# A hybrid decoder layer on eight cores: transfers and transposes reordered in the front, in the rounds and behind them

## The chip, the cores and the metric

One Trainium2 chip, eight cores, one program on all of them. Each core computes one prompt (2048 tokens) and 16 sample sequences of 8 tokens; no core talks to another. The metric is the device time in microseconds of the slowest core; several executions are timed and the median is given. All times of the profile below are of core 2, the slowest of the profiled execution.

## What is computed

One decoder layer. For every token: RMSNorm with a shift and a scale that come from a conditioning vector, a product with `w_in` into six parts (q, f, i, g, u, v), a gated linear recurrence over the tokens (from q, f, i, g) beside a spatial gate inside chunks of 128 tokens (from u, v), a product with `w_out`, a gated residual; then a second norm, a SwiGLU block and a second residual.

```python
mod = (jax.nn.silu(c) @ w_ada + b_ada)[:, None, :]
sh1, sc1, g1, sh2, sc2, g2 = jnp.split(mod, 6, axis=-1)
h = rmsnorm(x, norm_pre_mix) * (1.0 + sc1) + sh1
z = h @ w_in
zq, zf, zi, zg, zu, zv = jnp.split(z, [...], axis=-1)
oa, s_new = hgrn2_mixer(zq, zf, zi, zg, lb, gnorm_w, s0)
ob, v_rows = chunk_mlp_mixer(zu, zv, ln_v_g, ln_v_b, w_spatial, b_spatial)
m = jnp.concatenate([oa, ob], axis=-1) @ w_out
x = x + g1 * rmsnorm(m, norm_post_mix)
h2 = rmsnorm(x, norm_pre_ffn) * (1.0 + sc2) + sh2
f = (jax.nn.silu(h2 @ w_gate) * (h2 @ w_up)) @ w_down
x = x + g2 * rmsnorm(f, norm_post_ffn)
```

In `hgrn2_mixer` the keys are scaled by decay factors that are running products of the forget gate; `v_rows`, the normed values of the last chunk, and the recurrent states are outputs too.

## The kernel before

The five engines run five programs written out by hand (`pe_program`, `act_program`, `dve_program`, `pool_program`, `sp_program`), each a fixed order of instructions. They meet only at semaphores: `Ev` makes one with a list of keys, `.at(key)` raises it, `.by(key)` is the value to wait for. So an instruction that waits holds up all that stands behind it in its engine's program. TensorE's order is made by `pe_order` (L104 on); the other programs follow the same loops.

Tiles of 128 tokens are numbered 1 to 16 (prompt) and 0 (samples); a group is four tiles. The stages:

- **The front.** SP loads the x of group 1 of the prompt (norm "0" in the code), POOL loads the first third of `w_ada` and `w_in` (cast from float32 to bf16 on the way: two pairs of heads for f and q, L1556, then the columns I, V, U, G, L1559). TensorE transposes x, makes the modulation (`ada`), and computes f, q, then zi, zv, zu of tiles 1 to 4; transposes group 2's x (norm "1"), and computes zg. POOL runs `second_half` and `decay_k` per head, and per tile 1 to 4 `value_rstd` and `value_gain` (L1580 and around); between these it issues the quarters 0 to 4 of the rest of `w_ada` (`load_quarter`, L1398) and `w_out` (L1580), and makes the keys of tile 1 (`keys(1)`, L1478 and L1479). SP waits for `ada`, loads `w_spatial`, the LayerNorm gain and, when that has landed, its bias (L1737), waits for tile 1's zi, loads norm "1"'s x (L1671), transposes the keys of tile 1 by DMA (`keys_transposed`, L1711), waits for tile 1's zg, loads the first residual rows and, after the transposes of norm "1", norm "2"'s x.
- **The rounds**, R = 8 to 24 (`of_round`, L96). Round R has one head of a group (f, q), one tile's projections (zv, zi, zg, zu), the recurrence of tile m = R-7 (`sc`, `spt`, `ds`, `o`) and the output product `wo` of tile x = R-8. `o` ends in DVE's `gated_outputs` (L1157), SP transposes the result by DMA (`mixed_transposed`, L1718: oab to oabT), and `wo` of the next round reads it. SP's program of a round: wait until the earlier x1 rows are stored, load the next x rows (L1722), `mixed_transposed(m)`, `keys_transposed(m+1)`, load a group's x in every fourth round (L1671), store the x1 rows (L1727). In rounds 8 and 12 ScalarE takes the squares of the next norm's x (`norm_squares`, L719) between its other copies. In round 9 TensorE spreads a gate (`gs`, 0), ScalarE copies it to Gbc (L872), and the first `wo` follows.
- **Rounds 19 to 22.** Tile 16's `v_rows` are stored from Pi (`o_vp`, L1750); round 20's reciprocal (L1101) overwrites Pi. The second norm of tiles 5 to 8 goes in pairs, ("B", 0) and ("B", 1): `load_pair` (L1680) on SP, squares on ScalarE, `scale` and `shift` (L1027, L1036) on DVE, `pair_transposed` (L1690) on SP. From round 21 on TensorE interleaves gate/up units (`gu`, u0 to u3 in round 21) with the sample sequences (`seq`), which need masked keys (`mask_keys`, L1233), a bf16 copy of a state (`sequence` on ScalarE, L854) and DVE's updates (L1241, L1245). DVE's `product` (L1254) frees the banks of a unit.
- **Behind the rounds** (`REST`): the other gate/up units, and between them by `AFTER_UNIT` the samples' last steps: `wo(0)` after unit 6, then its squares, residual, and the second norm of the samples ("S2"). Then the down products, and the same for the second half of the tokens.

Of the kernel before, what the change touches and what calls it, by code (L numbers as in the profile page):

```python
# [49 lines left out]
              6: [("wo", 0)], 10: [("gs", 3)], 11: [("tS", "S2", 0), ("tS", "S2", 1)]}  # L50
# [53 lines left out]
def pe_order():  # L104
# [8 lines left out]
    for R in ROUNDS:  # L113
# [16 lines left out]
        if v is not None:  # L130
            out.append(("zv", v))
        if m is not None:
            out += [("ds", m), ("o", m)]
        if R == 9:
            out += [("gs", 0), ("q",) + gh]
# [38 lines left out]
def build_nc():  # L174
# [17 lines left out]
    with ExitStack() as es:  # L192
# [119 lines left out]
        l_vecs = Ev("ld_vecs", [0], 16); l_c = Ev("ld_c", [0], 16); l_ws = Ev("ld_ws", [0], 16); l_ln = Ev("ld_ln", [0, 1], 16)  # L312
# [386 lines left out]
        def act_program(e):  # L699
# [215 lines left out]
            for R in ROUNDS:  # L915
# [11 lines left out]
                if v is not None:  # L927
                    spatial_values(v)
                    key_factor(*gh)
                if m is not None:  # L930
                    output_squares(m)
# [5 lines left out]
                if R == 9:  # L937
                    gate_spread(0)
# [31 lines left out]
            for n, u in enumerate(REST):  # L970
# [11 lines left out]
                elif n == 6:  # L982
# [3 lines left out]
                elif n == 9:  # L986
                    gate_wide(3)
                    norm_squares("S2")
                elif n == 10:
                    gate_spread(3)  # L990
            for n, i in enumerate(DOWN[0]):
# [10 lines left out]
        def dve_program(e):  # L1002
# [268 lines left out]
            e.wait_ge(*l_ln.all())  # L1271
# [18 lines left out]
            for R in ROUNDS:  # L1290
# [13 lines left out]
                if R == 21:  # L1304
                    mask_keys(0)
                    product(units[0])
                    value_rows(0)
# [28 lines left out]
                if v is not None:  # L1336
# [7 lines left out]
                    if R == 20:  # L1344
                        scale(("B", 0))
                        shift(("B", 0))
# [6 lines left out]
            for n, u in enumerate(REST):  # L1353
# [8 lines left out]
                if n == 7:  # L1362
# [4 lines left out]
                if n == 10:  # L1367
                    scale("S2")
                if n == 11:
# [13 lines left out]
        def pool_program(e):  # L1383
# [112 lines left out]
            def value_gain(i):  # L1496
# [3 lines left out]
                if i == 1:  # L1500
                    e.wait_ge(*l_ln.all())
# [64 lines left out]
            for k in (I_, V_, U_, G_):  # L1566
                load_cols(k)
            for h in range(4):
                second_half(1, h)
                decay_k(1, h)  # L1570
            for i in (1, 2, 3, 4):
# [4 lines left out]
                if i < 3:  # L1576
                    load_quarter(2 * i - 2)
                    load_quarter(2 * i - 1)
                elif i == 3:
                    e.dma_start(out=wO[:].rearrange("p (k n) -> p k n", k=4), in_=w_out.rearrange("p (k n) -> p k n", k=4)).then_inc(*l_wo.at(0))  # L1580
                else:
                    load_quarter(4)
                if i == 3:
                    keys(1)
            for R in ROUNDS:
# [19 lines left out]
                if R == 20:  # L1605
                    keys(0)
                    norm_rstd(("B", 0))
                    blocks_upto(UP_FIRST[R])
# [288 lines left out]
```

## Time and profile before

| | us |
|---|---|
| median of the runs (lowest 933.3) | 933.8 |
| the profiled execution | 937.39 |
| its span on core 2, first to last instruction | 935.8 |
| spans of the eight cores | 917.6 to 935.8 |
| TensorE's mean granted clock on core 2, share of full | 0.953 |

In the profiled execution TensorE is busy for 821.4 us (88%) of the span, VectorE for 420.2 (45%), GpSimd for 364.5 (39%), ScalarE for 296.3 (32%). Read it from TensorE: its idle time is 114 us, nearly all of it before 540 us, so the question for each edit is which wait of TensorE it ends and what ends next.

### The profile page before, as it was taken

How to read it: one execution, taken by the hardware profiler on the slowest of the kernel's cores; microseconds unless marked ns; L12 is line 12 of the kernel's file. 1: busy time of each engine (PE TensorE's matmuls, PEld its weight loads, DVE VectorE, ACT ScalarE, POOL GpSimd, SP SyncE). 2: the span in 40 equal slices, each digit the busy share in tenths (PEclk: the TensorE clock that was granted, in tenths of full speed). 3: DMA queues.
4: the chain of work that ended last, by engine and by line, in shares of the span. 5: the costliest groups of instructions: out<-in, count | busy, mean ns of one | idle time of the engine just before them, and what ended most of it. 6: DMA issues, size and time to landing. Idle time of an engine off the chain costs nothing.

```text
span 935.8 us, 15198 instructions; the slowest of 8 cores (917.6 to 935.8 us)
## 1 busy us (share of the span) xinstructions
PE 821.4 (88%) x4804; PEld 414.1 (44%) x4804; DVE 420.2 (45%) x632; ACT 296.3 (32%) x614; POOL 364.5 (39%) x454
## 2 busy tenths in 40 slices
PE   0498648895989989779998999999999999999995
PEld 0443424453454455434444444444455555554442
DVE  1175356886688987776551422133322222221111
ACT  2252534454357557233323311123121111110111
POOL 3112524676567876635332541134411111002232
PEclk9898879999899999789999999999999999999998
DMA  8999594569455236789979498746554444401332
GB/s 176 167 167 202 82 223 70 110 127 189 100 129 182 75 107 147 141 244 238 240 186 163 81 163 151 136 131 207 157 91 68 68 69 68 68 1 46 114 111 90
DMA packets 80798, 123.68 MB, mean 132 GB/s; under 512 B 44353, under 2 KB 44481, under 8 KB 80082
## 3 DMA queue, kind: packets, MB, share of 16 engines
q0 software_dynamic: 20528, 49.82, 34.0%
q1 hardware_dynamic: 60194, 72.90, 27.8%
q8 instruction: 42, 0.69, 0.3%
q14 instruction: 34, 0.28, 0.1%
HBM read 139.86 MB, written 22.81 MB: 174 GB/s over the span
## 4 chain that ended last, share of the span: by engine, by line
PE 60%; DMA 19%; DVE 9%; issue 5%; POOL 3%; ACT 2%; SPq 1%; DVEq 0%; POOLq 0%; ACTq 0%
PE pp L459 39%; PE pp L624 17%; DMA xa<-xp 5%; DMA wI<-w_in 4%; DMA oabT<-oab 3%; PE pp L490 2%; DMA ktok<-kf 2%; DVE Pi L1101 2%; DMA x1d<-xr 2%; DVE xa L1031 1%; DMA Gbc<-s 1%; DVE Sst L1147 1%; DMA o_vp<-Pi 1%; ACT junk L719 1%; DMA o_ss<-Gbc 1%
## 5 line engine op out<-in xcount | busy, mean ns | idle before, releaser
L459 PE MATMUL pp<-hT,qk 128*128 128x512 bf16 x880 | 199.5, 382 | 2.6 <-DVE Gbc L1245 1.7
L459 PEld LDWEIGHTS pp<-hT,qk 128*128 128x128 bf16 x880 | 85.2, 98 | 101.1 <-issue 6.6
L719 ACT ACTIVATE junk<-pp 128x128 bf16<-128x128 f32 (+2 forms) x103 | 53.7, 522 | 220.5 <-PE pp L624 134.0
L459 PE MATMUL pp<-wI,hT 128*128 128x512 bf16 x512 | 118.0, 385 | 5.6 <-DVE qk L1118 2.3
L1209 DVE SCALAR_TENSOR_TENSOR mt<-pp,rm,Gbc 128x1024 f32<-128x1024 f32 x33 | 41.3, 1250 | 116.7 <-POOL rm L1412 116.7
L1515 POOL TENSOR_TENSOR xr<-mt,xr 128x1024 f32<-128x1024 f32 x33 | 80.4, 2438 | 33.4 <-DVE mt L1209 28.6
L1254 DVE TENSOR_TENSOR wI<-Pi,pp 128x512 bf16<-128x512 f32 x45 | 30.9, 687 | 125.0 <-ACT Pi L883 125.0
L459 PE MATMUL pp<-wO,oabT 128*128 128x512 bf16 x272 | 70.2, 418 | 17.1 <-DMA oabT<-oab 13.1
L459 PEld LDWEIGHTS pp<-wI,hT 128*128 128x128 bf16 x512 | 50.3, 99 | 69.2 <-issue 13.2
L1254 DVE TENSOR_TENSOR wI<-Pb,pp 128x512 bf16<-128x512 f32 x43 | 29.5, 687 | 106.7 <-ACT Pb L883 106.7
L883 ACT ACTIVATE Pi<-pp 128x512 f32<-128x512 f32 (+1 forms) x55 | 29.7, 540 | 128.6 <-PE pp L459 128.6
L1551 POOL DMA_DIRECT2D qk<-w_gate x33 | 18.6, 565 | 132.5 <-PE pp L459 132.5
L624 PE MATMUL pp<-vx,wI 128*128 128x512 bf16 x288 | 67.4, 379 | 0.0
L1410 POOL TENSOR_SCALAR rm<-ssm 128x1 f32<-128x1 f32 x33 | 9.7, 294 | 148.0 <-ACT junk L719 147.3
L490 PE MATMUL pp<-hT,wI 128*128 128x512 bf16 x256 | 64.6, 403 | 0.9 <-DVE vx L1165 0.9
L883 ACT ACTIVATE Pb<-pp 128x512 f32<-128x512 f32 (+1 forms) x55 | 29.0, 527 | 113.8 <-PE pp L459 113.8
L624 PE MATMUL pp<-wO,wI 128*128 128x512 bf16 x256 | 60.5, 379 | 0.0
L1101 DVE RECIPROCAL Pi<-Pb 128x512 f32<-128x512 f32 x17 | 56.8, 3344 | 4.1 <-DMA o_vp<-Pi 4.1
L648 PE MATMUL pp<-ident,xa 128*128 128x128 f32 x160 | 27.2, 325 | 34.2 <-DVE xa L1031 26.7
L459 PEld LDWEIGHTS pp<-wO,oabT 128*128 128x128 bf16 x272 | 28.0, 106 | 53.6 <-issue 30.0
L719 ACT ACTIVATE junk<-xa 128x1024 bf16<-128x1024 f32 x32 | 33.7, 1054 | 31.9 <-DMA xa<-xp 29.1
L624 PEld LDWEIGHTS pp<-vx,wI 128*128 128x128 bf16 x288 | 28.2, 98 | 34.0
(257 smaller groups left out, 1253.2 us busy)
## 6 DMA issues: line engine op xcount, KB each, us to landing
x1d<-xr SPq DMA_DIRECT2D x17, 512.0 KB, 4.9
xr<-x1d SPq DMA_DIRECT2D x17, 512.0 KB, 3.8
qk<-w_gate POOLq DMA_DIRECT2D x33, 256.0 KB, 6.0
xa<-xp SPq DMA_DIRECT2D x16, 512.0 KB, 19.8
xr<-xp SPq DMA_DIRECT2D x16, 512.0 KB, 5.5
xa<-x1d SPq DMA_DIRECT2D x16, 512.0 KB, 5.2
yp<-xr SPq DMA_DIRECT2D x16, 512.0 KB, 2.7
qk<-w_up POOLq DMA_DIRECT2D x22, 256.0 KB, 7.0
```

Of the source, the lines that this page charges most:

```text
L459: i_ = e.matmul(out, lhsT=lhs(kc), rhs=rhs(kc), start=(kc == 0), stop=(kc == 7))
L490: i_ = e.matmul(out, lhsT=head_w(kind, h, kc), rhs=hT[:, buf_of(g), kc, :], start=(kc == 0), stop=(kc == 7))
L624: i_ = e.matmul(pr[:, half * 512:(half + 1) * 512], lhsT=act_at(j, part, c0, 128), rhs=wd_at[j][:, half * 512:(half + 1) * 512], start=(j ...
L648: i_ = e.transpose(out=out[:, t * 128:(t + 1) * 128], in_=xa[:, t, c * 128:(c + 1) * 128], identity=ident[:])
L719: e.activation(out=junk[:, 0:n], in_=src, func=AF.Square, scale=scale, accum_out=acc).then_inc(*out_ev[0].at(out_ev[1]))
L883: e.activation(out=tf[n % 2][:, 0:w], in_=bank(fills["gu", u][0][0])[:, 0:w], func=AF.Silu).then_inc(*e_si.at(u))
L1101: e.reciprocal(out=Pi[:], in_=Pb[:]).then_inc(*e_Pi.at((g, h)))
L1209: e.scalar_tensor_tensor(out=mt[:], in0=pr[:, :], scalar=rm[:, 0:1], in1=Gbc[:, smp, :], op0=ALU.mult, op1=ALU.mult).then_inc(*e_mt.at((ki ...
L1254: e.tensor_tensor(out=act_at(u[1], u[2], 0, n), in0=tf[k % 2][:, 0:n], in1=bank(fills["gu", u][0][1])[:, 0:n], op=ALU.mult).then_inc(*e_ac ...
L1410: e.tensor_scalar(out=out, in0=src, scalar1=EPS, scalar2=None, op0=ALU.add).then_inc(*e_pe.at(k))
L1515: e.tensor_tensor(out=xr[:, b, :], in0=mt[:], in1=xr[:, b, :], op=ALU.add).then_inc(*(e_x1 if kind == "m" else e_y).at(i))
L1551: e.dma_start(out=ring[k % NRING], in_=(w_gate if w == "gate" else w_up)[j]).then_inc(*l_blk[k % NRING].at((sg_, j, w)))
```

## The change

Front: POOL issues quarters 0 to 3, `w_out` and quarter 4 at once, behind the columns of `w_in` (after both `ada` products), and makes the keys of tile 1 right after the last `decay_k`. SP starts `w_spatial` and the two LayerNorm rows after the first `ada` product instead of the second, issues the two rows without a wait between them (each has a semaphore of its own), loads norm "1"'s x after the last transpose of norm "0" instead of after tile 1's zi, and no longer waits for zg. Rounds: in round 9 the gate's spread and its copy stand ahead of `ds`, `o` and the output squares; below round 20 SP issues the two transposes ahead of the wait for the x1 store and the x load; `o_vp` is issued in round 19; in round 20 POOL does value_rstd and value_gain ahead of ("B", 0)'s rstd and eight block loads; DVE does ("B", 0)'s scale and shift in round 21, behind `mask_keys(0)` and `value_rows(0)` and ahead of the first `product`; SP's `pair_transposed(("B", 0))` and `load_pair(("B", 1))` move from round 20 to round 21, behind that round's transposes. Behind the rounds: `wo(0)` and what follows it one unit later, "S2" two units later.

```diff
-              6: [("wo", 0)], 10: [("gs", 3)], 11: [("tS", "S2", 0), ("tS", "S2", 1)]}
+              7: [("wo", 0)], 10: [("gs", 3)], 13: [("tS", "S2", 0), ("tS", "S2", 1)]}
...
@@ pe_order
+        if R == 9:
+            out.append(("gs", 0))
         if m is not None:
             out += [("ds", m), ("o", m)]
         if R == 9:
-            out += [("gs", 0), ("q",) + gh]
+            out.append(("q",) + gh)
...
@@ act_program, rounds
+                if R == 9:
+                    gate_spread(0)
                 if m is not None:
                     output_squares(m)
...
                 if m is not None:
                     state_copy(m)
-                if R == 9:
-                    gate_spread(0)
...
@@ dve_program, rounds
                 if R == 21:
                     mask_keys(0)
+                    value_rows(0)
+                    scale(("B", 0))
+                    shift(("B", 0))
                     product(units[0])
-                    value_rows(0)
...
                     normed_values(v)
-                    if R == 20:
-                        scale(("B", 0))
-                        shift(("B", 0))
...
@@ pool_program, front
+            e.wait_ge(*e_ada.by(0))
+            for n in range(4):
+                load_quarter(n)
+            e.dma_start(out=wO[:].rearrange("p (k n) -> p k n", k=4), in_=w_out.rearrange("p (k n) -> p k n", k=4)).then_inc(*l_wo.at(0))
+            load_quarter(4)
             for h in range(4):
                 second_half(1, h)
                 decay_k(1, h)
+            keys(1)
             for i in (1, 2, 3, 4):
                 if i == 2:
                     norm_rstd("1")
                 value_rstd(i)
                 value_gain(i)
-                if i < 3:
-                    load_quarter(2 * i - 2)
-                    load_quarter(2 * i - 1)
-                elif i == 3:
-                    e.dma_start(out=wO[:].rearrange("p (k n) -> p k n", k=4), in_=w_out.rearrange("p (k n) -> p k n", k=4)).then_inc(*l_wo.at(0))
-                else:
-                    load_quarter(4)
-                if i == 3:
-                    keys(1)
...
                 if R == 20:
                     keys(0)
-                    norm_rstd(("B", 0))
-                    blocks_upto(UP_FIRST[R])
                 if v is not None:
                     value_rstd(v)
                     value_gain(v)
+                if R == 20:
+                    norm_rstd(("B", 0))
+                    blocks_upto(UP_FIRST[R])
...
@@ sp_program, front
-            e.wait_ge(*e_ada.by(0))
+            e.wait_ge(*e_ada.by(1))
             e.dma_start(out=wsraw, in_=wspat).then_inc(*l_ws.at(0))
             for k, (dst, row) in enumerate(((lng, R_LNG), (lnb, R_LNB))):
-                if k == 1:
-                    e.wait_ge(*l_ln.by(0))
...
-            e.wait_ge(*e_zi.by(1))
+            e.wait_ge(*e_trc.by(("0", 7)))
             load_group("1")
             keys_transposed(1)
-            e.wait_ge(*e_zg.by(1))
             load_x("x", 1)
...
@@ sp_program, rounds
-                if R == 20:
-                    e.wait_ge(*e_vr.by(16))
-                    e.dma_start(out=o_vp, in_=vrows[16][:]).then_inc(*s_v.at(16))
...
+                if R < 20:
+                    if m is not None:
+                        mixed_transposed(m)
+                    keys_transposed(R - 6)
                 if x is not None and x > 1:
                     e.wait_ge(*x1_stored(x - 1))
                     load_x("x", x + 1 if x < 16 else 0)
                 for j in SEQ_AT.get(R, [])[0:1]:
                     store_s0(j)
-                if m is not None:
+                if m is not None and R >= 20:
                     mixed_transposed(m)
-                if R < 23:
+                if 20 <= R < 23:
                     keys_transposed(R - 6)
...
                 if R == 20:
                     keys_transposed(0)
+                if R == 21:
                     pair_transposed(("B", 0))
                     load_pair(("B", 1))
...
                     load_pair(("B", 0))
+                if R == 19:
+                    e.wait_ge(*e_vr.by(16))
+                    e.dma_start(out=o_vp, in_=vrows[16][:]).then_inc(*s_v.at(16))
                 if x is not None:
                     store_x1(x)
```

## Rows read from the trace of the kernel before

**Rows 1.** Waits of TensorE: total us, times, longest us.

```profile
PE pp L459 <- DMA oabT<-oab: 13.1, 4, 9.6
PE pp L527 <- DMA ktok<-kf: 11.8, 1, 11.8
PE pp L560 <- DVE p2b L1233: 4.0, 1, 4.0
```

**Rows 2.** The chain that ended last: start us, us, what.

```profile
67.03 27.04 DMA xa<-xp
...
111.82 20.21 DMA ktok<-kf
...
209.81 14.91 DMA x1d<-xr
225.77 8.17 DMA oabT<-oab
...
364.95 7.30 DMA o_vp<-Pi
...
496.86 15.42 DMA oabT<-oab
```

**Rows 3.** Stretches: us, busy PE, PEld, DVE, ACT, POOL, clock, DMA share, GB/s.

```profile
40.30:96.20 55.90, 45.87 (x250) 22.51 (x250) 31.01 (x36) 23.47 (x40) 11.28 (x15) 0.87 0.97 175
96.20:104.00 7.80, 5.39 (x27) 4.63 (x28) 4.07 (x7) 4.70 (x8) 2.89 (x5) 0.56 0.00 0
104.00:141.70 37.70, 22.50 (x139) 11.06 (x138) 16.88 (x33) 15.27 (x32) 15.80 (x21) 0.82 0.96 190
...
105.00:110.00 5.00, 4.47 (x21) 2.08 (x22) 1.28 (x4) 3.13 (x6) 3.04 (x6) 1.00 0.74 121
```

**Rows 4.** SP's issues in order of time, norm "2"'s x in the front.

```profile
114.75 11.21 SPq L1671 DMA_DIRECT2D xa<-xp  x4
```

**Rows 5.** ScalarE in order of time, end of round 8.

```profile
141.80 1.06 ACT L719 ACTIVATE junk<-xa 128x1024 bf16<-128x1024 f32 x1 [0.34 <-DMA xa<-xp]
...
142.86 0.58 ACT L812 ACTIVATE vx<-pp 128x512 bf16<-128x512 f32 x1
```

**Rows 6.** TensorE in order of time: the first, the fifth and the sixth `wo`.

```profile
154.24 5.29 PE L459 MATMUL pp<-wO,oabT 128*128 128x512 bf16 x16 [4.06 <-ACT Gbc L872]
...
234.08 6.32 PE L459 MATMUL pp<-wO,oabT 128*128 128x512 bf16 x16 [9.55 <-DMA oabT<-oab]
...
252.70 3.61 PE L459 MATMUL pp<-wO,oabT 128*128 128x512 bf16 x16
```

**Rows 7.** VectorE in order of time: `gated_outputs(5)` in round 12.

```profile
219.32 1.12 DVE L1157 SCALAR_TENSOR_TENSOR oab<-pp,ro,vx 128x128 bf16<-128x128 f32 x4
```

**Rows 8.** VectorE in order of time, rounds 20 and 21.

```profile
372.34 3.35 DVE L1101 RECIPROCAL Pi<-Pb 128x512 f32<-128x512 f32 x1 [4.14 <-DMA o_vp<-Pi]
...
384.69 3.49 DVE L1027 SCALAR_TENSOR_TENSOR xa<-xa,rp 128x1024 f32<-128x1024 f32 x2
388.10 4.50 DVE L1036 TENSOR_TENSOR xa<-xa 128x1024 bf16<-128x1024 f32 x2
...
413.75 0.68 DVE L1254 TENSOR_TENSOR wI<-Pi,pp 128x512 bf16<-128x512 f32 x1
```

**Rows 9.** TensorE in order of time: u1 in round 21, first unit of round 22.

```profile
395.87 5.67 PE L459 MATMUL pp<-hT,qk 128*128 128x512 bf16 x16
...
422.82 1.46 PE L459 MATMUL pp<-hT,qk 128*128 128x512 bf16 x6 [0.46 <-DMA hT<-xa]
```

**Rows 10.** SP's issues in order of time, rounds 20 and 21.

```profile
394.92 1.83 SPq L1680 DMA_DIRECT2D xa<-x1d  x2
...
405.25 1.46 SPq L1718 DMA_TRANSPOSE oabT<-oab  x1
```

**Rows 11.** SP's transfers on xa, 390 to 400 us: issue to landing.

```profile
DMA to landing us min/median/max: 3.1/4.8/6.6
```

**Rows 12.** ScalarE in order of time: squares of ("B", 1), first half.

```profile
402.24 1.05 ACT L719 ACTIVATE junk<-xa 128x1024 bf16<-128x1024 f32 x1
```

**Rows 13.** TensorE in order of time: `wo(0)` behind the rounds.

```profile
512.42 5.30 PE L459 MATMUL pp<-wO,oabT 128*128 128x512 bf16 x16 [2.75 <-DMA oabT<-oab]
```

More of the change, by code:

```diff
@@ L311, in build_nc @@
         e_gx = Ev("act_gwide", (1, 3)); e_gs = Ev("pe_gspread", range(4)); e_gbc = Ev("act_gbc", range(4))
-        l_vecs = Ev("ld_vecs", [0], 16); l_c = Ev("ld_c", [0], 16); l_ws = Ev("ld_ws", [0], 16); l_ln = Ev("ld_ln", [0, 1], 16)
+        l_vecs = Ev("ld_vecs", [0], 16); l_c = Ev("ld_c", [0], 16); l_ws = Ev("ld_ws", [0], 16); l_ln = [Ev("ld_ln%d" % k, [0], 16) for k in range(2)]
         l_ada = [Ev("ld_ada%d" % sec, range(2), 16) for sec in range(2)]
@@ L981, in act_program @@
                     gate_spread(2)
-                elif n == 6:
+                elif n == 7:
                     out_square("m", 0)
@@ L987, in act_program @@
                     gate_wide(3)
-                    norm_squares("S2")
                 elif n == 10:
                     gate_spread(3)
+                elif n == 11:
+                    norm_squares("S2")
             for n, i in enumerate(DOWN[0]):
@@ L1270, in dve_program @@
             e.wait_ge(*e_suD.by("rs"))
-            e.wait_ge(*l_ln.all())
+            e.wait_ge(*l_ln[1].by(0))
             for h in range(4):
@@ L1361, in dve_program @@
                     gated_outputs(0)
-                if n == 7:
+                if n == 8:
                     post_norm("m", 0)
@@ L1366, in dve_program @@
                     shift(("C", 0))
-                if n == 10:
+                if n == 12:
                     scale("S2")
-                if n == 11:
+                if n == 13:
                     sample_gain("S2")
@@ L1500, in value_gain @@
                 if i == 1:
-                    e.wait_ge(*l_ln.all())
+                    e.wait_ge(*l_ln[0].by(0))
                 e.tensor_tensor(out=vln(i), in0=gv[:], in1=lng[:], op=ALU.mult).then_inc(*e_vl.at(i))
@@ L1637, in pool_program @@
                     output_rstd(0)
-                if n == 6:
+                if n == 7:
                     out_rstd("m", 0)
@@ L1642, in pool_program @@
                     norm_rstd(("C", 0))
-                if n == 9:
+                if n == 11:
                     norm_rstd("S2")
-                if n == 11:
+                if n == 13:
                     sample_shift("S2")
@@ L1731, in sp_program @@
             load_group("0")
-            e.wait_ge(*e_ada.by(0))
+            e.wait_ge(*e_ada.by(1))
             e.dma_start(out=wsraw, in_=wspat).then_inc(*l_ws.at(0))
             for k, (dst, row) in enumerate(((lng, R_LNG), (lnb, R_LNB))):
-                if k == 1:
-                    e.wait_ge(*l_ln.by(0))
-                e.dma_start(out=dst[:], in_=bass.AP(vecs.tensor, row * 128, [[0, 128], [1, 512]])).then_inc(*l_ln.at(k))
-            e.wait_ge(*e_zi.by(1))
+                e.dma_start(out=dst[:], in_=bass.AP(vecs.tensor, row * 128, [[0, 128], [1, 512]])).then_inc(*l_ln[k].at(0))
+            e.wait_ge(*e_trc.by(("0", 7)))
             load_group("1")
             keys_transposed(1)
-            e.wait_ge(*e_zg.by(1))
             load_x("x", 1)
```

## The prediction

> **What bounds the kernel now.** I read the page's busy shares first: TensorE works 88% of the span and no other engine half of it, so TensorE's idle time is what can be won. Of its 114 us, the wait view names the ones this change touches: 13.1 us for the transposed mixer outputs (oabT), 11.8 us for the first transposed keys (ktok), 4.0 us for the first masked keys (p2b) [rows 1]. I then read the chain that ended last, because those waits end in transfers. It shows transfers that are slow for where they stand, not for their size: norm "1"'s last x tile 27.0 us, ktok 20.2 us, an x1 store 14.9 us with the oabT behind it, `o_vp` 7.3 us, the samples' oabT 15.4 us [rows 2]. Last I read windows over the front, for the DMA engines: their share is 0.97 from 40.3 to 96.2 us, 0.00 from 96.2 to 104.0, 0.96 from 104.0 to 141.7 [rows 3]. So the front has two bounds: TensorE's waits, and a stream of transfers with one hole of 7.8 us.
>
> The sum is made against this execution (937.4 us, 935.8 of it the span). It stands 3.6 us over the median of the runs, and I carry the difference in us over to the median, 933.8.
>
> **The front.** On TensorE's side the edits take away nearly everything: with `keys(1)` right after the last `decay_k`, ktok is issued some 30 us before the 111.8 us of [rows 2], and norm "1"'s x starts after the last transpose of norm "0" (near 47 us) instead of at 67.0 us [rows 2]. On that account `ds(1)` would come some 20 us earlier: 11.8 us of ktok [rows 1], about 6 of the wait ahead of norm "1"'s transposes, 2 to 3 of the value chain, from which POOL's issues and keys are gone. But the transfers do not shrink. The two loaded stretches are 55.9 + 37.7 = 93.6 us, and the second starts thin (0.74 in its first filled 5 us [rows 3]), which I count as 2 us. Laid end to end from 40.3 us they end near 132, not 141.7: 9.6 us won. What ends last there is norm "2"'s x, and ScalarE takes its squares inside round 8, ahead of the copies that free TensorE's banks: the last square starts at 141.80 us just as the last tile lands, the gate copy follows at 142.86 [rows 5]. So the next late thing is this square, at 132. From it to the first `wo` I count the square and the copy (1.06 + 0.58 [rows 5]), two groups of 8 matmuls at half of the 3.61 us of a full-clock `wo` [rows 6], the gate's spread, `ds` and `o`, about 2 us: 7.2 us, so `wo(1)` at 139.3 instead of 154.24. The 4.06 us wait for Gbc ahead of it [rows 6] is inside this, since its copy now stands ahead of the output squares. Front with round 9: **15 us off**. Bounds: 20 us if norm "2"'s x does not hold; 8 us if the x rows are served later in the mixture. The other cost is I, V and U: x that was loaded behind them now shares with them, and TensorE should wait about 4 us longer for I near 62 us; it lies ahead of the bound and costs nothing more while that bound holds.
>
> POOL's issues at 42 to 46 us lie in a gap in which POOL waits for the first scan; cost nothing there. (What it costs if they block is the third rival.)
>
> **Rounds below 20.** The oabT of tile 5 is ready when `gated_outputs(5)` ends, 219.32 + 1.12 = 220.4 us [rows 7], but is issued at 225.77, since SP waits for the x1 store issued at 209.81 and landed 14.9 us later [rows 2]. With transposes first it is issued at 220.5. It still stands in SP's queue behind that store and behind one x load that has moved ahead of it, so I let it land near 228 instead of 233.9. `wo(5)` waits 9.55 us now and then runs at half clock, 6.32 us where 3.61 is the price at full clock [rows 6]. I take 5.9 us of the wait and 1 of the clock: **7 us off**. Bounds 3 and 11. In the other rounds SP's wait is no bound of TensorE; the x loads come up to 11 us later in a round but are needed in the next. No cost.
>
> **Rounds 19 to 22.** Two edits against each other. `o_vp`, issued when its rows are ready (362.3 us) rather than at 364.95 after an x1 store, should land near 370 instead of 372.3, so the reciprocal that waits 4.14 us for it [rows 8] starts 2 us earlier, with what follows; and `mask_keys(0)` no longer stands behind 3.49 + 4.50 us of scale and shift [rows 8]. But those 8 us now stand ahead of the first `product`, which frees the banks of u1. I work it out: masked keys at 382.5 (their transpose lands then), value rows to 384.7, scale and shift to about 391, product to 391.7. So u1 starts near 391.9 instead of 395.87 [rows 9]: 4 us won. What is late next is ("B", 1). Its load was issued at 394.92 [rows 10]; now it stands on SP behind `mixed_transposed(14)`, which waits for `gated_outputs(14)` near 397, and behind one more transpose and ("B", 0)'s own two. That is 403 to 404.5 for the issue and, with 3.1 to 6.6 us to land [rows 11], 408 to 410 for the data. ScalarE takes these squares at 402.24 today [rows 12] and in program order ahead of the next sequence's state copy and the silu of u2. So TensorE gets a new wait of about 9 us at `seq(2)`, and the product that ends today at 414.4 [rows 8] ends near 420. Round 22's first unit, today at 422.82 [rows 9], I put at 428: **5 us lost**. Bounds: 1 us won (the data lands after 3.1 us, scale and shift at the speed of ("B", 1)'s) to 9 lost.
>
> **Behind the rounds.** `wo(0)` waits 2.75 us and then takes 5.30 us at half clock instead of 3.61 [rows 13, 6]. One more unit in front of it is 3.5 us of work, more than the wait: **4.5 us off** (2.75 + 1.7). Bounds 2 and 5. "S2" has dozens of us of slack before its units.
>
> **Sum:** -15 - 7 + 5 - 4.5 = -21.5 us: 916 for the profiled kind of execution, **912** as a median.
>
> **The rivals.** *First, the new wait in round 21 stays hidden, and the front is not held by norm "2".* Then round 21 costs nothing and the front gives 20: -20 - 7 - 4.5 = -31.5, 902 us. For it: the ring of SP is empty at that time, and the 6.6 us [rows 11] was a load behind transposes. Against it: the order of SP's program is plain. *Second, the weights crowd out SP's transfers.* ktok took 20.2 us when it was issued behind `w_out` [rows 2], and norm "2"'s four x issues took 11.2 us [rows 4], that is, SP stood there with a full queue. With five quarters and `w_out` queued early, `w_out`'s large packets meet norm "2"'s x and the transposes behind it, which end where they end today but for some 6 us; the store in round 12 stays as slow: -7 - 3 + 5 - 3 = -8, 926 us. The Trainium skill, DMA: Bandwidth & Descriptors, section "Queues, rings and completion order", says that an engine takes turns between queues packet by packet; by it a queue's speed hangs on the size of the other's packets, which is this rival, and ktok's 20.2 us behind `w_out` agree with it. *Third, on the other side: POOL stands still in its issues.* Its six transfers come when seven of `w_in` are still out. SP's row shows what a full queue does: issues of about 0.5 us become 5 [rows 4]. If POOL is held until the last columns have landed (near 86.7 us), `second_half` of the first head starts 33 us late, and with it the chain that ends in `decay_k` and the scores: `ds(1)` about 17 us later than today; less 5 us of Gbc, 7, 4.5, plus 5: +6, 940 us; over +2% only with more. It turns to a loss from a hold past some 80 us. Against it: ten transfers were out at once near 32 us and POOL's issues took 0.6 to 1.0 us. *Fourth, nothing of it is on the path:* the DMA stream decides alone and only `wo(0)` and Gbc gain: 928 us.
>
> **How the numbers follow.** Forecast 0.50, first rival 0.18, second 0.20, third 0.05, fourth 0.07. A difference of 2% (18.7 us, 915.1) is about what a measurement of this kernel can tell from no change. Faster by more: of the forecast's own range (904 to 921) 0.37, plus the first rival 0.18, plus 0.02 of the second: 0.57. Slower by more: the third rival's upper end and the unforeseen, 0.05. Within: 0.38. The range takes the sums of the good and the bad bounds short of their ends: 899 to 926.
>
> **What would show it.** Right: ktok's wait on TensorE gone; DMA share over 0.9 without a hole from 40 to about 130 us; a wait of some 8 us in round 8 or 9 ended by ScalarE, whose squares wait for norm "2"'s x; `wo(5)`'s wait at 3 to 4 us; a new wait at `seq(2)` behind ScalarE's state copy (L854), itself behind the squares of ("B", 1); none before `wo(0)`. Wrong: POOL's issues near 44 us much over 1 us each, or no hole closed.

## The result and the profile after the change

The changed kernel takes 926.57 us (median) beside 933.8: ratio 0.9924, 95% interval 0.9896 to 0.9951. The prediction said 912 us with a range of 899 to 926, so the time lies 0.6 us above the range, and of the 21.5 us forecast a third came. The profiled execution took 925.69 us, span 924.1 on core 5 (905.6 to 924.1 over the cores).

First the waits of TensorE, as in [rows 1]: total us, times, longest us.

```profile
PE pp L556 <- ACT hSb L856: 17.5, 3, 11.7
PE pp L461 <- DMA oabT<-oab: 16.3, 5, 7.5
```

The wait for the first transposed keys (11.8 us) and the one for the masked keys (4.0 us) are gone; oabT costs 16.3 us instead of 13.1, and at the top stands the wait for ScalarE's copy of a sample state, which was 2.3 us before. TensorE in order of time shows where each falls (start us, us, what, and in brackets the idle time before it):

```profile
133.93 3.61 PE L461 MATMUL pp<-wO,oabT 128*128 128x512 bf16 x16
...
204.94 3.61 PE L461 MATMUL pp<-wO,oabT 128*128 128x512 bf16 x16 [3.21 <-DMA oabT<-oab]
...
353.35 5.27 PE L461 MATMUL pp<-wO,oabT 128*128 128x512 bf16 x16 [7.47 <-DMA oabT<-oab]
...
365.20 1.02 PE L461 MATMUL pp<-hT,qk 128*128 128x512 bf16 x4 [2.13 <-DVE wI L1257]
...
384.90 0.25 PE L556 MATMUL pp<-qkS,hSb 128*128 128x8 bf16 x4 [11.67 <-ACT hSb L856]
...
504.16 3.61 PE L461 MATMUL pp<-wO,oabT 128*128 128x512 bf16 x16 [2.61 <-DMA oabT<-oab]
...
524.05 1.89 PE L461 MATMUL pp<-hT,qk 128*128 128x512 bf16 x8 [1.59 <-DVE wI L1257]
```

The first `wo` starts at 133.93 instead of 154.24, without the 4.06 us for Gbc; the fifth waits 3.21 us instead of 9.55 [rows 6]. Then a `wo` in round 21 waits 7.47 us and runs at 5.27 us where 3.61 is the price; seq(2) waits 11.67; and `wo(0)` still waits 2.61 us [rows 13].

One core's rows are not enough, since the slowest core is another one after the change. So I cut each core's profile at four marks that every version has (the starts of the first, twelfth, fifteenth and sixteenth `wo` in order of time) and took the median of the eight cores for each stretch:

| us | first `wo` starts | 1st to 12th | 12th to 15th | 16th to end |
|---|---|---|---|---|
| before | 151.1 | 202.0 | 76.4 | 474.3 |
| after | 134.1 | 197.3 | 88.0 | 474.6 |
| forecast by the terms of the sum | -15 | -7 | +5 | -4.5 |
| measured | -17.0 | -4.7 | +11.6 | +0.4 |

The rounds from 20 on gave back most of what the front had won. Where nothing in it was changed, a stretch repeats within 3.6 us from version to version, so the runs below are read by them first and by the time second.

### The profile page after: what moved, and what is told of

It is laid out like the page before. It is cut to its first block, busy times and chain, and to the rows that moved or that the text cites. A ratio compares the mean times of both kernels' runs of the same rounds, so it can differ in the third digit from the quotient of the medians.

```text
span 924.1 us, 15197 instructions; the slowest of 8 cores (905.6 to 924.1 us)
## 1 busy us (share of the span) xinstructions
PE 816.1 (88%) x4804; PEld 412.6 (45%) x4804; DVE 415.0 (45%) x632; ACT 295.8 (32%) x614; POOL 359.8 (39%) x454
## 4 chain that ended last, share of the span: by engine, by line
PE 66%; DMA 16%; DVE 9%; issue 4%; ACT 2%; SPq 1%; POOL 1%; DVEq 0%; ACTq 0%; POOLq 0%
PE pp L461 43%; PE pp L626 17%; DMA xa<-xp 5%; DMA wI<-w_in 4%; DMA oabT<-oab 4%; PE pp L492 3%; DMA Gbc<-s 2%; DVE Pi L1104 1%; DVE xa L1034 1%; PE pp L650 1%; DVE Sst L1150 1%; DVE oab L1160 1%; DVE Pb L1082 1%; DMA hT<-xa 1%; ACT junk L721 1%
## 5 line engine op out<-in xcount | busy, mean ns | idle before, releaser
L461 PE MATMUL pp<-wO,oabT 128*128 128x512 bf16 x272 | 64.8, 394 | 16.3 <-DMA oabT<-oab 16.3
L461 PE MATMUL pp<-hT,tb 128*128 128x512 bf16 x176 | 43.3, 391 | 1.4 <-DVE wI L1257 0.9
```

The costliest lines, as they stand in the source:

```text
L461: i_ = e.matmul(out, lhsT=lhs(kc), rhs=rhs(kc), start=(kc == 0), stop=(kc == 7))
```

## The experiments

Each ratio is against the kernel before, run beside it on the same chip. The medians of the eight cores:

| run | first `wo` | 1st to 12th | 12th to 15th | 16th to end | ratio, 95% interval |
|---|---|---|---|---|---|
| changed again (e5) | 136.3 | 197.2 | 88.5 | 476.2 | 0.9940, 0.9915 to 0.9965 |
| e6 front undone | 151.4 | 198.8 | 86.7 | 474.2 | 1.0094, 1.0060 to 1.0128 |
| e7 transposes first, alone | 152.1 | 197.7 | 77.2 | 475.6 | 0.9976, 0.9954 to 0.9998 |
| e1 ("B", 0) first on SP | 136.7 | 195.3 | 78.3 | 474.8 | 0.9784, 0.9724 to 0.9843 |
| e14 squares later | 136.1 | 198.2 | 84.5 | 474.0 | 0.9907, 0.9874 to 0.9940 |
| e3 rounds 20, 21 undone | 135.4 | 197.8 | 79.6 | 475.2 | 0.9782, 0.9688 to 0.9877 |
| e9 o_vp late | 136.5 | 197.5 | 87.7 | 476.3 | 0.9908, 0.9878 to 0.9938 |
| e13 rounds 19 to 21 undone | 135.6 | 197.1 | 77.5 | 476.3 | 0.9822, 0.9770 to 0.9874 |
| e2 weights later | 136.9 | 198.6 | 87.4 | 476.6 | 0.9863, 0.9803 to 0.9922 |
| e11 weights held | 136.3 | 198.7 | 88.2 | 471.9 | 0.9851, 0.9806 to 0.9896 |
| e4 behind the rounds undone | 137.6 | 198.3 | 87.4 | 475.3 | 0.9887, 0.9850 to 0.9924 |
| e10 behind the rounds, alone | 152.0 | 200.4 | 76.8 | 474.0 | 1.0018, 0.9973 to 1.0063 |
| e8 four mends | 137.1 | 197.1 | 79.6 | 474.0 | 0.9810, 0.9782 to 0.9838 |
| e12 first unit early | 136.3 | 198.2 | 78.2 | 474.0 | 0.9787, 0.9741 to 0.9833 |
| e15 both mends | 137.7 | 197.6 | 78.8 | 472.0 | 0.9815, 0.9765 to 0.9865 |

**The control**, the changed kernel unaltered:

> The changed kernel once more, unaltered, beside the runs that follow: 925 to 928 us, ratio near 0.992; TensorE's waits of rounds 20 and 21 near 7 and 11.5 us again.

930.97 us is over the expected times, but the kernel before took 937.93 us beside it, so the ratio is near the first one. TensorE's two waits are 4.25 and 12.22 us on the slowest core here.

### The front and the transposes below round 20

e6 puts the front's part of POOL's and SP's programs and round 9 back:

```diff
-            e.wait_ge(*e_ada.by(0))
-            for n in range(4):
-                load_quarter(n)
...
-            e.wait_ge(*e_trc.by(("0", 7)))
...
+            e.wait_ge(*e_zi.by(1))
             load_group("1")
             keys_transposed(1)
+            e.wait_ge(*e_zg.by(1))
```

> The changed kernel with the edits of the front and of round 9 undone; rounds and what follows as changed. Theory (the front gave about 17 us, and the rounds from 20 on lost about 12): the first wo starts near 151 us on the cores' median instead of 134, and the time is 940 to 944 us, slower than the kernel before. Rival (the transfers alone set the front's end, so its edits gave 5 us or less): 929 to 932 us.

947.33 us is over the 940 to 944 expected, but the kernel before stood some 4 us higher too (937.93): with the front as before the rest of the change is a loss of 0.9%. Against the control, run in the same series, the front is worth 1.0094 - 0.9940 = 1.54%, 14.4 us, and the first `wo` moves by 15.1. The rival is out.

e7 makes the transposes the first thing of a round in the kernel before:

```diff
+                if R < 20:
+                    if m is not None:
+                        mixed_transposed(m)
+                    keys_transposed(R - 6)
                 if x is not None and x > 1:
                     e.wait_ge(*x1_stored(x - 1))
...
-                if m is not None:
+                if m is not None and R >= 20:
                     mixed_transposed(m)
-                if R < 23:
+                if 20 <= R < 23:
                     keys_transposed(R - 6)
```

> The kernel before with one edit: below round 20 SP issues the two transposes ahead of the wait for the x1 store and the x load. Theory (worth the wait in round 12 and no more): wo of tile 5 waits 2 to 4 us on the slow cores instead of 9.6, the medians of the cores at the sixth wo come 4 us earlier, 928 to 930 us. Rival (that wait was one core's bad luck, which the other cores do not have): under 2 us, 932 to 934 us.

The fifth `wo` waits 2.6 us on the cores' median instead of 5.9. From the first to the twelfth `wo` it is 197.7 us instead of 202.0, or of the 200.4 of e10, whose rounds are also those of the kernel before: 3 to 4 us on the median core, and 2.2 us in the time (interval 0.2 to 4.3). The mechanism is real, its size is between the two cases: the slow core of the profiled execution had more of that wait to lose than the others.

### Round 21: whose order makes the wait of 11.7 us

ScalarE in order of time in the changed kernel shows what its copy stood behind:

```profile
380.13 1.06 ACT L721 ACTIVATE junk<-xa 128x1024 bf16<-128x1024 f32 x1 [10.51 <-DMA xa<-x1d]
...
383.08 1.06 ACT L721 ACTIVATE junk<-xa 128x1024 bf16<-128x1024 f32 x1 [1.80 <-DMA xa<-x1d]
...
384.14 0.61 ACT L856 ACTIVATE hSb<-gv 128x512 bf16<-128x512 f32 x1
```

Both halves of the squares of ("B", 1) wait for x, 12.3 us together, and the copy for seq(2) follows them at once. SP's issues tell why x is late:

```profile
359.92 0.37 SPq L1722 DMA_DIRECT2D xr<-xp  x1
367.06 0.34 SPq L1702 DMA_DIRECT2D o_ss<-Gbc  x1
370.12 1.22 SPq L1718 DMA_TRANSPOSE oabT<-oab  x1
...
372.82 2.56 SPq L1690 DMA_TRANSPOSE hT<-xa  x2
376.17 1.49 SPq L1680 DMA_DIRECT2D xa<-x1d  x2
```

VectorE has finished ("B", 0)'s shift at 363.1 (below), but SP first waits for a sample state (367.06) and for the round's mixer outputs (370.12). e1 moves two lines up:

```diff
+                if R == 21:
+                    pair_transposed(("B", 0))
+                    load_pair(("B", 1))
                 for j in SEQ_AT.get(R, [])[0:1]:
                     store_s0(j)
...
                 if R == 20:
                     keys_transposed(0)
-                if R == 21:
-                    pair_transposed(("B", 0))
-                    load_pair(("B", 1))
```

> The changed kernel, but in round 21 SP transposes ("B", 0) and loads ("B", 1) before it stores the first sample state and transposes the mixer outputs. Theory (SP's order in round 21 is what costs): the transposes are issued near 362 to 363 us instead of 372.8, the load near 366 instead of 376.2, so the squares of ("B", 1) end near 374; TensorE's wait at seq(2), 11.7 us in the changed kernel, falls under 3 us, and the first unit of round 22 starts 7 to 10 us earlier: 917 to 920 us. Rival (the data of ("B", 1) is not what seq(2) waits for, or round 22 has a later bound of its own): the wait stays over 8 us or comes back in round 22, and the time stays at 925 to 927 us.

919.46 us, ratio 0.9784, and the stretch falls from 88 to 78.3 us. On its slowest core the rows of SP and the wait are (SP's issues, then TensorE):

```profile
369.10 0.33 SPq L1722 DMA_DIRECT2D xr<-xp  x1
369.94 4.13 SPq L1690 DMA_TRANSPOSE hT<-xa  x2
375.37 2.71 SPq L1680 DMA_DIRECT2D xa<-x1d  x2
```

```profile
383.82 0.25 PE L556 MATMUL pp<-qkS,hSb 128*128 128x8 bf16 x4 [3.74 <-ACT hSb L856]
```

The transposes now follow the x load by 0.8 us. The wait is 3.74 us here and 0.66 to 6.06 on the eight cores (median 4.5), against 11.3 to 12.2 in the changed kernel. So it did not fall under 3 us as the theory said, but the stretch lies within 2 us of the kernel before (76.4): SP's order in that round makes the loss.

e14 leaves the data late and moves only ScalarE's squares one unit back:

```diff
-                        if u == units[1]:
+                        if u == units[2]:
                             norm_squares(("B", 1))
```

> The changed kernel with one edit: ScalarE takes the squares of ("B", 1) one unit later, behind the silu of the third unit. Theory (the wait at seq(2) is ScalarE's order: its state copy stands behind squares that wait for late data): the data come as late as now, the 11.7 us at seq(2) go, and what stays is a wait of 4 to 6 us one unit later, at seq(3), or ahead of the first unit of round 22; from the twelfth to the fifteenth wo 81 to 84 us, ratio 0.985 to 0.988. Rival (whatever waits for ("B", 1) gives the time back in full in round 22, whose first unit needs it): 87 to 88 us, ratio 0.992.

The stretch is 84.5 us, ratio 0.9907: 0.5 us beyond the theory's range and 2.5 us short of the rival's, while the ratio is nearer to the rival's and does not separate the run from the control. TensorE on the slowest core of that run, at seq(2) and seq(3):

```profile
378.96 0.25 PE L556 MATMUL pp<-qkS,hSb 128*128 128x8 bf16 x4
...
391.12 0.25 PE L556 MATMUL pp<-qkS,hSb 128*128 128x8 bf16 x4 [7.96 <-ACT hSb L856]
```

seq(2) no longer waits; seq(3), whose copy now stands behind the squares, waits 7.96 us (7.4 to 8.3 on the eight cores, more than the 4 to 6 expected). So ScalarE's order decides which step waits, and SP's order how long.

e3 undoes the moves of rounds 20 and 21 on all engines, e13 the early `o_vp` as well, e9 that alone:

```diff
                 if R == 21:
                     mask_keys(0)
+                    product(units[0])
                     value_rows(0)
-                    scale(("B", 0))
-                    shift(("B", 0))
-                    product(units[0])
...
+                    if R == 20:
+                        scale(("B", 0))
+                        shift(("B", 0))
...
                 if R == 20:
                     keys_transposed(0)
-                if R == 21:
                     pair_transposed(("B", 0))
                     load_pair(("B", 1))
```

> The changed kernel with the moves of rounds 20 and 21 undone (GpSimd's order in round 20, scale and shift of ("B", 0) back in round 20, its transposes and the load of ("B", 1) back in SP's round 20); the early o_vp stays. Theory (these moves cost about 9 us, the wait at seq(2), and won about 4, the masked keys): seq(2)'s wait of 11.7 us goes, waits of 3 to 5 us for the masked keys and the first products come back, the wait for the mixer outputs in round 20 stays near 7 us; 920 to 922 us. Rival (the loss of rounds 20 to 22 comes from the early o_vp and from transfers, not from these moves): 925 to 928 us.

> The changed kernel with every move of rounds 19 to 21 undone, the early o_vp too. Theory (the early o_vp, with its wait for the mixer outputs, makes the 3 us that were left): from the twelfth to the fifteenth wo 76 to 77 us as in the kernel before, the wait for the gate spread behind the reciprocal back at 4 to 5 us, the one for the mixer outputs of round 20 under 2 us; ratio 0.975 to 0.978. Rival (the rest comes with the earlier front, by which transfers meet that did not): 79 to 80 us as with the early o_vp, ratio 0.980.

```diff
+                if R == 20:
+                    e.wait_ge(*e_vr.by(16))
+                    e.dma_start(out=o_vp, in_=vrows[16][:]).then_inc(*s_v.at(16))
...
-                if R == 19:
-                    e.wait_ge(*e_vr.by(16))
-                    e.dma_start(out=o_vp, in_=vrows[16][:]).then_inc(*s_v.at(16))
```

> The changed kernel with o_vp issued at the head of round 20 as before; all else as changed. Theory (the early o_vp only trades the wait for the reciprocal, 4.6 us on TensorE, for the wait for the mixer outputs behind the same weights, 7.5 us): the first wait is back, the second falls to under 2 us, and the stretch from the twelfth to the fifteenth wo stays within 2 us of the changed kernel's 88 us: 925 to 931 us. Rival A (the early o_vp is worth the 2 us the prediction gave it): 2 us longer. Rival B (it costs the 4 us by which that stretch stays above the kernel before when the other moves are undone): 84 us, 4 us less in the time.

The stretch is 79.6 us in e3 and 77.5 in e13, where the kernel before has 76.4 and e7 77.2. So the moves of rounds 20 and 21 cost 8 to 9 us; the 2 us between e3 and e13 lie within the scatter. In e3 the wait at seq(2) is down to 1.9 us on all cores and the product waits are there (up to 2.1 and 4.4 us), but no wait for the masked keys: the one for oabT ahead of it, 4.3 to 11.0 us, covers them. e9 agrees with its theory, not with its rivals: undone alone, the early `o_vp` changes nothing (87.7 us). Its waits of rounds 20 and 21 on the slowest core, as in the first view:

```profile
PE pp L556 <- ACT hSb L856: 11.5, 1, 11.5
PE pp L590 <- DVE mt L1212: 6.8, 1, 6.8
```

The wait behind the reciprocal is back at 6.8 us, and the one for oabT has gone. The early `o_vp` trades one for the other. In the time e3 (0.9782) is as fast as e1 (0.9784): nothing shows that the moves of rounds 20 and 21 win anything, even in the order of e1.

### Transposes behind weights

The chain of the changed kernel has these pieces for the mixer outputs of tiles 5 and 13 and of the samples (start us, us):

```profile
198.12 6.68 DMA oabT<-oab
...
343.65 9.57 DMA oabT<-oab
...
485.30 18.73 DMA oabT<-oab
```

GpSimd's issues around the second and the third, in order of time:

```profile
334.10 0.64 POOL L1553 DMA_DIRECT2D qk<-w_gate  x1
...
336.30 0.57 POOL L1553 DMA_DIRECT2D qk<-w_gate  x1
...
482.67 0.62 POOL L1627 DMA_DIRECT2D qk<-w_down  x1
...
487.78 1.06 POOL L1627 DMA_DIRECT2D vx<-w_down  x2
```

Five weight blocks are queued from 334.10 on, and the transpose of round 20, issued as soon as its data were there, comes 7.3 us behind the last of them. Ten are queued from 482.67 on, around the third transpose. e2 leaves three of these for the next round:

```diff
-UP_LAST = {19: 5, 22: 14, 23: 18, 24: 22}
+UP_LAST = {19: 2, 22: 14, 23: 18, 24: 22}
```

> The changed kernel, but GpSimd issues two instead of five gate/up blocks in round 19; the other three come with round 20's, after the value gain. Theory (in round 20 the transposed mixer outputs land when the weights queued ahead of them have landed): the transpose issued at 343.7 us lands 3 to 5 us later instead of 9.6, TensorE's wait before wo of round 20, 7.5 us, falls to 2 to 3 us, and wo of round 21 comes 3 to 5 us earlier, unless the later blocks become a wait at the second unit; 922 us. Rival (the transpose is slow for the x rows and sample states ahead of it on SP's own queue): the landing takes 8 to 10 us as now, the wait stays near 7 us: 926 us.

The query on oabT in round 20 of e2 says:

```profile
who waited for it (us, times):
  PE pp L461: 1.7, 1
...
DMA to landing us min/median/max: 3.9/3.9/3.9
```

3.9 us to land instead of 9.57, a wait of 1.7 instead of 7.47: the theory is right about the transpose (3.2 to 4.4 us on the eight cores, where the changed kernel has 6.5 to 10.3). The time is 927.55 us and not the 922 expected, the stretch 87.4 us as before, because seq(2)'s wait is as long as ever (11.5 us on the slowest core), and because of VectorE:

```profile
349.30 6.40 DVE L1039 TENSOR_TENSOR xa<-xa 128x1024 bf16<-128x1024 f32 x2
```

```profile
349.97 2.40 POOL L1517 TENSOR_TENSOR xr<-mt,xr 128x1024 f32<-128x1024 f32 x1
352.28 1.20 POOL L1490 TENSOR_TENSOR oab<-mxb,vx 128x512 bf16<-128x512 f32 x1
```

The shift of ("B", 0) takes 6.40 us while GpSimd adds the residual and the gated mix, and the product that frees the next unit's banks comes behind it: TensorE waits 5.06 us there instead of 2.13. It is 6.40 or 6.41 us on all eight cores. In the changed kernel, with GpSimd idle or at tiny tiles, it takes 2.35 on all eight:

```profile
360.73 2.35 DVE L1039 TENSOR_TENSOR xa<-xa 128x1024 bf16<-128x1024 f32 x2
```

e11 makes the same test behind the rounds: GpSimd holds its loads until the samples' outputs have landed.

```diff
                 if n == 1:
                     output_rstd(0)
+                if n == 2:
+                    e.wait_ge(*l_oT.by(0))
```

> The changed kernel; behind the rounds GpSimd waits, ahead of its third unit's loads, until the samples' transposed outputs have landed. Theory (a transpose lands when the weights queued with it have landed): the transpose lands 3 to 5 us after its issue instead of 16 to 19, wo(0) does not wait (2.6 us now), no later unit waits for the held blocks, 2 to 4 us less than the changed kernel, ratio near 0.990. Rival (it waits for something else, the store of the state or the residual row on SP's queue): it lands over 10 us after its issue and wo(0) waits as now, or the held weights turn into a wait of their own.

```profile
DMA to landing us min/median/max: 3.1/3.1/3.1
```

That is the query on oabT behind the rounds: 3.1 us instead of 18.73 (3.1 to 4.7 on the eight cores, where the changed kernel has 16.9 to 19.9). No core waits at `wo(0)`, and the last stretch is 471.9 us where the changed kernel has 474.6 and 476.2. The held blocks are not missed.

e4 undoes the edit behind the rounds on all engines, e10 makes it alone. TensorE's part of e4:

```diff
-              7: [("wo", 0)], 10: [("gs", 3)], 13: [("tS", "S2", 0), ("tS", "S2", 1)]}
+              6: [("wo", 0)], 10: [("gs", 3)], 11: [("tS", "S2", 0), ("tS", "S2", 1)]}
...
```

> The changed kernel with wo(0) after unit 6 and the second sample norm as before. Theory (one more unit in front of wo(0) won nothing, since one more weight transfer goes out ahead and the transposed outputs land that much later, and the later sample norm adds product waits of 1.6 and 0.9 us): 925 to 927 us, wo(0)'s wait 2 to 4 us. Rival (the prediction's step: 4.5 us were won here): 930 us.

> The kernel before with wo(0) one unit later and the second sample norm two units later, nothing else. Theory (one more weight transfer goes out ahead of wo(0), so the transposed outputs of the samples land 2 to 4 us later and the wait stays): from the sixteenth wo to the end 473 to 475 us on the cores' median as before (474.3), the time 933 to 939 us, ratio 1.00. Rival (the prediction's step): 4.5 us less, ratio 0.995.

e4 took 930.34 us, the rival's figure, but beside 939.92 for the kernel before, and its ratio (0.9887) is no worse than the changed kernel's. The last stretch is 475.3 us without the edit and 474.0 with it alone, beside 474.3 in the kernel before: no gain of 4.5 us in either, and e10's ratio is 1.0018. The wait did not simply stay, though. In e10 the transpose lands after 17.7 us on the cores' median instead of 15.5, and the wait before `wo(0)` falls from 2.8 to 1.6 us; behind it stand 2.5 us of product waits on all eight cores, as in the changed kernel, where the kernel before and e4 have 0.4.

### Versions that might beat both

e8 joins e1's order, e2's weights, e14's squares and an earlier transpose of ("B", 1). e12 drops e2's weights and computes the first unit of round 21 ahead of that round's `wo`. e15 joins e1 and e11.

e12 on TensorE:

```diff
+        if R == 21:
+            out += units[0:1]
         if R >= 10:
             out.append(("wo", x))
-        if R == 21:
-            out += units[0:1]
...
```

> The changed kernel with four edits of rounds 19 to 22: ("B", 0)'s transposes and ("B", 1)'s load first on SP in round 21; three of five weight blocks moved from round 19 to 20; ScalarE's squares of ("B", 1) one unit later; ("B", 1)'s transposes ahead of the fourth sample state's store. Theory (the order of these programs made the loss): no wait over 3 us at seq(2), none over 3 us at the mixer outputs of round 20, and the wait ahead of the first unit of round 22 (4.2 us in the run with the transposes first) under 2 us: 913 to 917 us. Rival (the later weights pass their wait on to shift of ("B", 0), which took 6.4 us instead of 2.4 where they were later): 918 to 921 us, no better than the first of these edits alone.

> The changed kernel with SP's order of round 21 as in the first experiment, ("B", 1)'s squares one unit later, its transposes ahead of the fourth sample state's store, and the first gate/up unit of round 21 ahead of that round's wo on TensorE, its silu and product likewise ahead. Theory (the wait for the transposed outputs of round 20 cannot be had back from the queue without passing it on, but a unit of 3.6 us can be computed in it): the wait before that wo falls from 5 to 8 us to 1 to 4, the product wait of 2.1 us after it goes; the stretch from the twelfth to the fifteenth wo is 72 to 75 us (first experiment 77.2): ratio 0.973 to 0.977. Rival (the next late thing is ("B", 1)): a wait of 4 us or more at the first unit of round 22, the stretch stays at 76 to 78 us, ratio 0.978 or above.

> The changed kernel with SP's order of round 21 of the first experiment and GpSimd's loads behind the rounds held until the samples' outputs have landed. Theory (the two lie in different stretches and add): 78 us from the twelfth to the fifteenth wo, 471 to 472 from the sixteenth to the end, ratio 0.974 to 0.977. Rival (the cores that the second mend helps are not those that set the time): ratio 0.978 as with the first alone.

None is better than e1 alone: 0.9810, 0.9787 and 0.9815 lie within each other's intervals and e1's. e3 is no slower either. In e8 the rival holds: the shift of ("B", 0) takes 6.40 us again. In e12 its time holds, but not its reason: no core waits 4 us at the first unit of round 22. e12's waits of rounds 20 to 22 on the slowest core:

```profile
PE pp L556 <- ACT hSb L856: 7.0, 1, 7.0
PE pp L521 <- DVE wI L1257: 5.4, 1, 5.4
...
PE pp L461 <- DMA oabT<-oab: 0.7, 1, 0.7
```

The wait for oabT is down to 0.7 us, and what it cost stands later. The rows of ScalarE, then VectorE, tell where:

```profile
374.34 0.63 ACT L826 ACTIVATE Sbf<-Sst 128x512 bf16<-128x512 f32 x1 [7.20 <-DVE Sst L1150]
...
382.42 1.05 ACT L721 ACTIVATE junk<-xa 128x1024 bf16<-128x1024 f32 x1
```

```profile
367.42 2.36 DVE L1039 TENSOR_TENSOR xa<-xa 128x1024 bf16<-128x1024 f32 x2
...
388.68 2.36 DVE L1039 TENSOR_TENSOR xa<-xa 128x1024 bf16<-128x1024 f32 x2
390.95 0.68 DVE L1257 TENSOR_TENSOR wI<-Pi,pp 128x512 bf16<-128x512 f32 x1
```

The 7.0 us are a state copy behind another copy on ScalarE (L826), which waits for VectorE's state update; VectorE comes to it only behind scale and shift of ("B", 0) (to 369.78). The 5.4 us are a product behind scale and shift of ("B", 1). ScalarE's squares of ("B", 1) do not wait for x on any core, so the data is no longer late: the next bound here is VectorE, which has a scale and a shift, 4.75 us together, ahead of small steps that TensorE waits for. In e15 the gain of the last stretch is there (472.0 us instead of e1's 474.8) but not seen in the time: its earlier stretches happen to be 1.0 and 2.3 us longer than e1's, within the scatter. The version to take is e1, 2.2% faster than the kernel before (1.6 to 2.8%), with two lines moved; e3, e8, e12 and e15 are not told from it.

## Why the prediction was wrong

The sum failed by three of its four terms, all in the same direction. Two left their bounds: rounds 19 to 22 (9 us lost at most) and the part behind the rounds (2 us won at least).

*The front, -15 us: -17.0 on the cores' median, 14.4 in the time (e6), and the bound was the one named.* The chain that ended last after the change:

```profile
98.47 23.73 DMA xa<-xp
...
123.88 0.94 ACT junk L721
125.40 1.14 ACT junk L721 x2
...
127.17 2.76 PE pp L461 x8
129.93 1.68 PE pp L582 x8
132.28 1.73 PE pp L492 x8
134.00 3.55 PE pp L461 x16
```

Norm "2"'s x, its squares, then the gate and the first `wo`. But x was expected at 132; its last tile lands at 124.78 and the last square starts at 125.40. So this core's first `wo` comes 20.3 us before the 154.24 of the forecast's core, not 15. That the term is near the median is in part luck: the median core had its first `wo` at 151.1 and less to win. The step "the transfers do not shrink" took the DMA share for a rate (stretch, busy times, clock, share, GB/s, as in [rows 3]):

```profile
40.30:96.20 55.90, 47.98 (x243) 24.92 (x241) 35.42 (x43) 27.78 (x47) 17.82 (x24) 0.87 1.03 194
96.20:104.00 7.80, 7.26 (x38) 4.10 (x37) 2.30 (x5) 4.40 (x8) 2.80 (x4) 0.93 1.02 182
104.00:124.80 20.80, 17.23 (x156) 8.97 (x154) 14.37 (x27) 10.24 (x23) 9.81 (x12) 1.00 0.97 214
```

The hole is closed, as forecast. But the first stretch, full in both kernels by its share (0.97 and 1.03), moves 194 GB/s instead of 175, and the last 214 instead of 190. In that first stretch all eight cores move 192 to 195 GB/s where the kernel before has 173 to 176; in the control it is 181 to 189, and with the front undone (e6) 174 on its slowest core. The wait of 8 us in round 8 or 9 that was to show the bound did not come; what is left of it are waits of 0.7 to 1.7 us. GpSimd's issues did not block: the third rival fell.

*Below round 20, -7 us: -3 to -4.* The landing was right (6.68 us from issue; the prediction had 7.5), and so was the wait (3.21 us). The step that failed took 5.9 us off one core's 9.55 and carried it over to the time; the median core had 3 to 4 us to win (e7), and the time moved by 2.2.

*Rounds 19 to 22, +5 us: +11.6.* The new wait at seq(2), "about 9 us", came where and why it was said, at 11.67: the load's second half needed 5.60 us and landed at 382.94. What failed is the credit of 4 us against it. The masked keys did come early, at 356.67, just as their transpose landed, but TensorE was not there: it waited for oabT until 353.35 and then had a slow `wo`, so u1 started 11.85 us behind the `wo` of its round; in the kernel before it was 12.8 (383.1 to 395.87 [rows 9]). That is 1 us and not 4; with the 11.67 it makes 10.7 of the 11.6. I had counted `o_vp` as 2 us earlier and never asked which transposes land in that round: the five blocks that GpSimd queues there had been covered by the wait behind the reciprocal, as they are again in e9.

*Behind the rounds, -4.5 us: 0.* "One more unit in front of it is 3.5 us of work, more than the wait" held the landing fixed. It moved too: 18.73 us from issue instead of 15.42 [rows 2], since GpSimd's own wait for `wo(0)` stands one unit later in its program and lets one more block out ahead (ten instead of nine). That is 3.3 us more to land against one unit of 3.5 us. On the cores' median it is 2.2 us more (e10), so 1.2 us of the wait were won; but 2.1 us went to product waits (2.5 instead of 0.4) that the sum put at nothing. The first of them, 1.59 us at 524.05, stands behind scale and shift of the next norm, ("C", 0), for which VectorE waits 2.23 us on GpSimd's rstd (0.39 before); the second is 0.92 us.

With -15, -4, +11.6 and 0 the sum is -7.4 us, and the medians differ by 7.2; the stretches of the table give -9.7, so this agreement is no better than their scatter. The second rival (weights crowd out SP's transfers) was the nearest: its mechanism decided round 20 and the samples' outputs, but not the front, where it was placed. That its 926 us meet the time is luck: it has 7 us for the front, which gave 14 to 17, and 5 us lost in rounds 19 to 22, which lost 11.6. (The fourth rival's 928 us has no sum; the two terms that it names, 4.5 and 4.06 us, give 925.)

The runs show the mechanism on two transposes: the one of round 20 lands after 3.9 us with the weights out of the way and after 9.57 behind them, the samples' after 3.1 and 18.73. The Trainium skill, DMA: Bandwidth & Descriptors, section "Queues, rings and completion order", says that an engine takes turns between queues packet by packet. By that rule a queue's pace hangs on what the others have in flight, and these landings agree with it.

## What to carry to other kernels

Moving a consumer later only helps if its data do not move with it, and if nothing behind it waits longer: before counting a step as cover, look for what else that step releases. When a step in one engine's fixed order is moved behind another, list everything that stands behind its *result* too; here two lines of SP's program held x for the next tiles and, through ScalarE's order, TensorE. And a gain read from the slowest core's longest wait is an upper end: take the median over the cores, and do not set a credit against a loss before the credit's own next bound is named.

## What the runs showed of the hardware

A small transpose by DMA is as slow as the weights around it: the one of the samples needs 3.1 us to land with the loads held and 18.73 us among ten blocks. In round 20 the two figures are 3.9 and 9.57. A DMA share near 1 is not a rate: at 0.97 and 1.03 the same stretch moved 175 and 194 GB/s.

VectorE's shift takes 2.35 us alone and 6.40 us beside GpSimd's 2.40 and 1.20: the excess of 4.05 us is near their sum of 3.60. The Trainium skill, SBUF — State Buffer, section "SBUF: two separate sides", says that a VectorE instruction with two inputs in SBUF and a GpSimd instruction that reads SBUF take turns at a shared pair of ports: the first holds it for the whole instruction, and the other waits. By that rule GpSimd's residual, once it falls into VectorE's shift (a sum of two tiles in SBUF), costs it its full length, and the trace agrees but for 0.45 us.
